# Decoder block on eight cores: one fp32 projection becomes row panels in split fp32r, with a six-slot weight ring

## The chip, the cores and the metric

One Trainium2 chip, eight cores in two dies (cores 0 to 3 and 4 to 7). All cores run the same program; core c owns 128 of the 1024 rows and carries the 128 rows before them as a halo. The metric is the device time of the slowest core in microseconds (us). Inside a core, TensorE (PE) multiplies, ScalarE (ACT) and VectorE (DVE) do elementwise work, GpSimd (POOL) does four small products, and SyncE (SP) issues the loads of the weights.

## The reference, cut to what matters

```python
x = x + 0.5 * swiglu(rms_norm(x), ...)              # FFN 1, width 2816
h = rms_norm(x);  p = h @ w_in
gb, gc, vc = jnp.split(p[..., :3072], 3, axis=-1)   # B, C, v of the convolution
q, k, v = ...                                       # 16 query heads, 2 key/value heads
y_conv = (gb * causal_depthwise_conv(gc * vc, conv_w)) @ w_conv_out
y_attn = sliding_window_attention(rms(q), rms(k), v, sinks) @ w_attn_out
g = sigmoid(h @ w_branch_gate + b).reshape(B, S, 2, 1024)
x = x + (g[:, :, 0] * y_conv + g[:, :, 1] * y_attn) @ w_out
x = x + 0.5 * swiglu(rms_norm(x), ...)              # FFN 2
```

All of it is float32, and so are the weights (some 108 MB for each core to read).

## The kernel before

**Weights as a stream.** All weights are cut into 206 pieces of 128x1024 float32, in the order of use; two pieces make a slab of 1 MB, and one DMA of SP loads one slab. `raw` has RAW = 8 slabs. From slab S_MORE = 69 on there are MORE = 2 more slabs, in memory that the attention has freed by then. SP issues the slabs in order (L304); slab s waits until both pieces of the slab that had its place are free (`raw_free`, L240).

**Two ways to multiply.** A *split* piece is first taken apart: ACT rounds it to fp32r (`w_hi`, L624), DVE subtracts (`w_lo`, L909), and PE makes three matmuls of 512 columns for each tile of 128 weight rows: activation hi by `w_hi` (L334), activation lo by `w_hi` (L335), activation hi by `w_lo` (L338). Six matmuls make a piece where 128 rows of the core are wanted. Its `raw` place is free when DVE has split it. The parts lie in a ring of RING = 5 slots; ACT is AHEAD = 4 pieces ahead of PE in program order and DVE 3, each waiting for the multiply of the piece that had the slot. A *whole* piece (`whole`, L87) is multiplied as it lies, in float32 (L358), and its `raw` place is free when PE has multiplied it.

**Stages and pieces.** FFN 1 up 0 to 43, FFN 1 down 44 to 65, queries 66 to 73, keys and values (KV) 74 and 75, then the mixed stage from CONVP = 76: for each channel tile m of eight, `PLAN` (L52) has C, v, gate, B, gate. C, v and B are whole pieces: the weight tile stands still, and 130 columns of `h32` (transposed rows with a halo of two) move, 8 matmuls a piece. The gates are split pieces (row panels of 512 columns in bank 7, four pieces to a panel). Then W_conv_out (YC, pieces 116 to 123, whole, 2 matmuls of 512 columns each), W_attn_out (YA, 124 to 131), W_out (OUTP, 132 to 139), FFN 2 up (UP2, 140 to 183) and down (184 to 205), all split.

**Work around the mixed stage.** For each m, DVE makes u = C * v (`conv_u`), ACT the first tap and DVE the others (`conv_taps`), and DVE multiplies by B. Attention comes in four groups at fixed pieces: PE `scores`, DVE `maximum`, ACT `exps`, POOL normalises `prob`, PE `turn_probs` and `weigh`. Each engine runs a list that is written out by hand, piece by piece; nothing overtakes on an engine. Borders between stages hold row norms: squares on ACT, the chain of small operations of `rsqrt` on DVE, `x_half` (L1007: adding a stage's result to x) and transposes of x on PE (`turn_x2`).

## Time and profile before

| | us |
|---|---|
| Median of three runs (429.23 to 429.71) | 429.49 |
| The profiled execution | 428.55 |
| Its span on the slowest core, core 6 | 426.8 |
| Spans of the other cores | 425.3 to 425.9 |
| PE busy on core 6 | 418.1 |
| DVE busy | 296.4 |
| ACT busy | 257.1 |

Between span and time of the profiled execution lie 1.75 us. In the timeline a row has start, duration, engine, line, operation, names, shapes and count; a bracket has the engine's idle time before it and what ended it. Ends of matmuls are modelled, so the distance of starts is the measure of what one costs. A float32 matmul leaves two records: x16 on L358 is eight matmuls.

### The profile page before, as it was taken

The numbers are of one execution on the slowest core, as the hardware profiler recorded it, in microseconds if no ns is written. First come the engines' busy times: TensorE is split into PE (matmuls) and PEld (weight loads), VectorE is DVE, ScalarE is ACT, GpSimd is POOL, SyncE is SP. The second block draws the span as 40 slices with busy tenths as digits, with TensorE's granted clock in tenths as the row PEclk, the third lists the DMA queues.
The fourth block names the chain that finished last, engine by engine and source line by source line (L and its number), as shares of the span: only waits on it lengthen the run. The fifth ranks groups of instructions, "written<-read, shape, count | busy, mean of one in ns | idle before, by whom it ended". The sixth has DMA issues, their size and how long they took to land.

```text
span 426.8 us, 5794 instructions; the slowest of 8 cores (425.3 to 426.8 us)
## 1 busy us (share of the span) xinstructions
PE 418.1 (98%) x2093; PEld 346.2 (81%) x2093; DVE 296.4 (69%) x432; ACT 257.1 (60%) x372; POOL 8.3 (2%) x9
## 2 busy tenths in 40 slices
PE   7989999999999999999999999999999999999996
PEld 5768888888888888888899999996587788888885
DVE  2759555555555545546778688674899899999974
ACT  4657444554455335536956543555578998888862
POOL 0000000000000000000000110110000000000000
PEclk9999999999999999999999999999999999999999
DMA  8999998555456455554879999878999999999980
GB/s 220 310 340 347 336 346 285 175 170 178 181 194 221 182 203 195 187 198 144 217 258 293 306 296 271 293 240 273 293 319 337 351 339 345 345 346 340 313 313 30
DMA packets 16445, 112.35 MB, mean 263 GB/s; under 512 B 1952, under 2 KB 1952, under 8 KB 3488
## 3 DMA queue, kind: packets, MB, share of 16 engines
q1 hardware_dynamic: 15984, 110.89, 77.4%
q10 hardware_dynamic: 432, 1.08, 1.5%
q8 instruction: 17, 0.28, 0.3%
q14 instruction: 12, 0.10, 0.1%
HBM read 111.44 MB, written 0.52 MB: 262 GB/s over the span
## 4 chain that ended last, share of the span: by engine, by line
PE 93%; DVE 2%; DMA 2%; ACT 2%; issue 1%; SPq 0%; ACTq 0%; DVEq 0%
PE bank L334 25%; PE bank L338 25%; PE bank L335 25%; PE bank L358 13%; PE bank L372 3%; DMA raw<-w_pieces 2%; PE bank L502 1%; DVE w_lo L909 1%; ACT h L735 1%; DVE h L917 1%; DVE x L1007 0%; ACT w_hi L624 0%; PE bank L479 0%; PE bank L478 0%; ACT h L627 0%
## 5 line engine op out<-in xcount | busy, mean ns | idle before, releaser
L909 DVE TENSOR_TENSOR w_lo<-raw,w_hi 128x1024 fp32r<-128x1024 f32 x158 | 190.6, 1232 | 45.5 <-ACT w_hi L624 44.0
L624 ACT ACTIVATE w_hi<-raw 128x1024 fp32r<-128x1024 f32 x154 | 160.6, 1058 | 91.3 <-PE bank L338 83.4
L334 PE MATMUL bank<-w_hi,h 128*128 128x512 f32 (+1 forms) x328 | 129.2, 396 | 3.2 <-ACT w_hi L624 1.7
L335 PE MATMUL bank<-w_hi,h 128*128 128x512 f32 (+1 forms) x328 | 125.7, 385 | 0.0
L338 PE MATMUL bank<-w_lo,h 128*128 128x512 f32 (+1 forms) x328 | 92.0, 386 | 0.3 <-DVE w_lo L909 0.3
L334 PEld LDWEIGHTS bank<-w_hi,h 128*128 128x128 f32 x328 | 61.6, 188 | 16.4 <-DVE h L917 2.4
L338 PEld LDWEIGHTS bank<-w_lo,h 128*128 128x128 f32 x328 | 60.2, 188 | 14.4 <-DVE w_lo L909 2.1
L335 PEld LDWEIGHTS bank<-w_hi,h 128*128 128x128 f32 x328 | 61.7, 188 | 10.9
L334 PE MATMUL bank<-w_hi,g_hi 128*128 128x512 f32 x164 | 64.8, 395 | 0.0
L335 PE MATMUL bank<-w_hi,g_lo 128*128 128x512 f32 x164 | 63.9, 389 | 0.0
L338 PE MATMUL bank<-w_lo,g_hi 128*128 128x512 f32 x164 | 47.0, 389 | 0.0
L358 PEld LDWEIGHTS bank<-h,raw 128*128 128x128 f32 x384 | 45.4, 190 | 1.1
L358 PE MATMUL bank<-h,raw 128*128 128x130 f32 x384 | 45.9, 274 | 0.0
L335 PEld LDWEIGHTS bank<-w_hi,g_lo 128*128 128x128 f32 x164 | 30.8, 188 | 6.4 <-issue 0.2
L338 PEld LDWEIGHTS bank<-w_lo,g_hi 128*128 128x128 f32 x164 | 30.8, 188 | 6.4
L334 PEld LDWEIGHTS bank<-w_hi,g_hi 128*128 128x128 f32 x164 | 30.8, 188 | 6.4 <-issue 0.2
L974 DVE SCALAR_TENSOR_TENSOR hid<-bank,rs,sil 128x256 f32<-128x256 f32 x33 | 14.9, 479 | 15.4 <-ACT sil L654 15.3
L982 DVE TENSOR_TENSOR g_lo<-bank,g_hi 128x512 fp32r<-128x512 f32 (+1 forms) x22 | 12.2, 554 | 18.5 <-ACT g_hi L661 18.4
L654 ACT ACTIVATE sil<-bank,rs 128x256 f32<-128x256 f32 x33 | 14.4, 470 | 17.0 <-PE bank L338 14.5
L909 DVE TENSOR_TENSOR w_lo<-more,w_hi 128x1024 fp32r<-128x1024 f32 x16 | 18.9, 1216 | 0.1
L624 ACT ACTIVATE w_hi<-more 128x1024 fp32r<-128x1024 f32 x16 | 16.9, 1061 | 3.0 <-PE bank L338 2.4
L793 ACT ACTIVATE cv<-cv,vec 128x128 f32<-128x128 f32 x8 | 3.2, 401 | 20.0 <-DVE cv L1105 20.0
(114 smaller groups left out, 245.7 us busy)
## 6 DMA issues: line engine op xcount, KB each, us to landing
raw<-w_slabs SPq DMA_DIRECT2D x93, 1024.0 KB, 9.8
more<-w_slabs SPq DMA_DIRECT2D x8, 1024.0 KB, 19.8
raw<-w_pieces SPq DMA_DIRECT2D x3, 768.0 KB, 10.0
x<-x_rows SPq DMA_DIRECT2D x2, 512.0 KB, 20.8
x<-biases ACTq DMA_DIRECT2D x2, 512.0 KB, 8.6
raw<-first SPq DMA_DIRECT2D x2, 384.0 KB, 4.2
out<-x SPq DMA_DIRECT2D x2, 256.0 KB, 4.8
cst<-table SPq DMA_DIRECT2D x1, 256.0 KB, 21.0
```

The source lines that it names most:

```text
L334: pe.matmul(dst, hi, w_hi[:, slot, cols], start=first, stop=False)
L335: pe.matmul(dst, lo, w_hi[:, slot, cols], start=False, stop=False)
L338: last = pe.matmul(dst, hi, w_lo[:, slot, cols], start=False, stop=stop)
L358: last = pe.matmul(dst, stationary, moving, start=first, stop=stop)
L372: return pe.transpose(dst, src, ident)
L502: last = pe.matmul(bank[:, 4, :], val[:, b, kv * P:(kv + 1) * P], probs[:, PT0 + b * N:PT0 + (b + 1) * N], start=b == 0 and probs is g2_hi ...
L624: nc.scalar.activation(w_hi[:, ring(p), :], raw_piece(p), ACT.Copy).then_inc(hi_made, 1)
L654: nc.scalar.activation(sil[:, c % 2, b * HC:(b + 1) * HC], src, ACT.Silu, scale=rs[:, stage, own:own + 1]).then_inc(silu_done, 1)
L735: nc.scalar.activation(h32[:, k, :], bank[:, 6 - k // 4 * 2 + k % 4 // 2, k % 2 * 256 + P - HALO:(k % 2 + 1) * 256], ACT.Copy, scale=vec[: ...
L909: nc.vector.tensor_tensor(lo, raw_piece(p), hi, ALU.subtract).then_inc(lo_made, 1)
L974: nc.vector.scalar_tensor_tensor(out=hid[:, c % 2, b * HC:(b + 1) * HC], in0=src, scalar=rs[:, stage, own:own + 1], in1=sil[:, c % 2, b * ...
L982: nc.vector.tensor_tensor(lo[:, start:start + w], bank[:, 4 + c % 2, 0:w], hi[:, start:start + w].bitcast(F32), ALU.subtract).then_inc(hid ...
```

## The change

- B becomes two row panels of 512 columns, four split pieces each, into bank 7: three fp32r matmuls for each weight tile as the gates have. ACT copies a panel out (`b_rows`), PE turns it to channels by four transposes (`turn_b`, bank 6), DVE multiplies 128x512 at once (`times_b`), twice instead of eight products of 128x128. `PLAN` puts the panels of B and of the gates between the pairs C, v.
- The first four pieces of W_conv_out (c 0 and 1, k 0 to 3) are split; so are their activations (`conv_hi` on ACT, `conv_lo` on DVE, 128x512). The other four stay whole.
- RING is 6 and AHEAD 5, paid for by scratch tiles that go into `prob` and `y32`. S_MORE becomes 70.
- Border before the mixed stage: `kv_sums`, the root and `norm_keys` come earlier, KV starts after four of eight tiles of `h32`. Border to FFN 2: the second `x_half` comes before a split instead of after one, squares and row factors two pieces later.
- SILU_AT and the first squares move by one piece, as AHEAD does.

```diff
-for _m in range(KT):
-    PLAN += [("C", _m), ("v", _m), ("gate", 2 * _m), ("B", _m), ("gate", 2 * _m + 1)]
+_panels = [("B", i) for i in range(4)] + [("gate", i) for i in range(4)] + [("B", i) for i in range(4, 8)]
+_panels += [("gate", i) for i in range(4, 16)]
+for _m, _n in enumerate((4, 2, 2, 4, 4, 2, 2, 4)):
+    PLAN += [("C", _m), ("v", _m)] + _panels[:_n]
+    _panels = _panels[_n:]
...
-RING = 5
+RING = 6
...
-        return PLAN[p - CONVP][0] != "gate"
-    return YC <= p < YA
+        return PLAN[p - CONVP][0] in ("C", "v")
+    return YC + PPC <= p < YA
...
+B_READ_AT = {AT["B", PPC * c + PPC - 1] + 1: c for c in range(2)}
+B_TURN_AT = {p + 2: c for p, c in B_READ_AT.items()}
...
+            def turn_b(c):
+                pe.wait_ge(b_read, c + 1)
+                if c:
+                    pe.wait_ge(y_ready, c)
+                for t in range(4):
+                    last = turn(bank[:, 6, t * P:(t + 1) * P], b_cols[:, t * P:(t + 1) * P])
+                last.then_inc(b_turned, 1)
...
-                if c == 0:
-                    pe.wait_ge(y_ready, k0 + 2)
+                if kk == 0:
+                    if i == 0:
+                        pe.wait_ge(y_split, 1)
+                    panel_piece(YC + i, k0, [((3, 6)[c], 1)], KT,
+                                lambda k, b: (g_lo[:, N + k * P:N + (k + 1) * P], g_lo[:, k * P:(k + 1) * P]))
+                    continue
...
+            def b_rows(c):
+                act.wait_ge(multiplied, AT["B", PPC * c + PPC - 1] + 1)
+                if c:
+                    act.wait_ge(b_turned, c)
+                nc.scalar.activation(b_cols, bank[:, 7, :], ACT.Copy).then_inc(b_read, 1)
+
+            def conv_hi():
+                act.wait_ge(y_ready, 1)
+                nc.scalar.activation(g_lo[:, N:2 * N], y32[:, 0:N], ACT.Copy).then_inc(y_hi, 1)
...
-                dve.wait_ge(multiplied, AT["B", m] + 1)
-                nc.vector.tensor_tensor(y32[:, m * P:(m + 1) * P], bank[:, 6, HALO:CONV], y, ALU.mult)\
-                  .then_inc(y_ready, 1)
+            def times_b(c):
+                dve.wait_ge(b_turned, c + 1)
+                y = y32[:, c * N:(c + 1) * N]
+                nc.vector.tensor_tensor(y, bank[:, 6, :], y, ALU.mult).then_inc(y_ready, 1)
...
                 if i == 2 * PPC - 1:
                     for k in range(4):
                         h2_lo(k)
+                    x_half(1, 1, bank[:, 1, :], 1.0, UP2).then_inc(x_made, 1)
                 weights(p)
...
-                if i == 0:
-                    x_half(1, 1, bank[:, 1, :], 1.0, UP2).then_inc(x_made, 1)
```

PE at W_conv_out, before. L372 is `turn_probs` of the last attention group, L358 the whole pieces (y is `y32`), L502 `weigh`, L334 the first matmul of W_attn_out:

```order
L372 MATMUL bank<-cst,prob 128x128 x8
L358 MATMUL bank<-raw,y 128x512 x6
L502 MATMUL bank<-g_hi,val 128x512
L502 MATMUL bank<-g_lo,val 128x512
L502 MATMUL bank<-g_hi,val 128x512
L502 MATMUL bank<-g_lo,val 128x512
L358 MATMUL bank<-raw,y 128x512 x10
L334 MATMUL bank<-w_hi,g_hi 128x512
```

After (L344, L345 and L348 are the three matmuls of a split piece, L514 is `weigh`), from the last of the four split pieces on:

```order
L344 MATMUL bank<-w_hi,g_lo 128x512
L345 MATMUL bank<-w_hi,g_lo 128x512
L344 MATMUL bank<-w_hi,g_lo 128x512
L345 MATMUL bank<-w_hi,g_lo 128x512
L348 MATMUL bank<-w_lo,g_lo 128x512 x2
L368 MATMUL bank<-raw,y 128x512 x8
L344 MATMUL bank<-w_hi,g_hi 128x512
```

Sixteen float32 matmuls have become eight, and four pieces of six fp32r matmuls stand ahead of them.

DVE at the border to FFN 2, before (L1007 is `x_half`, L917 the low part of the normed rows, L909 a split):

```order
L1007 SCALAR_TENSOR_TENSOR x<-bank,x 128x512
L909 TENSOR_TENSOR w_lo<-more,w_hi 128x1024
L917 SCALAR_TENSOR_TENSOR h<-bank,vec,h 128x128 x4
L909 TENSOR_TENSOR w_lo<-raw,w_hi 128x1024
L1007 SCALAR_TENSOR_TENSOR x<-bank,x 128x512
L909 TENSOR_TENSOR w_lo<-raw,w_hi 128x1024
```

After (L1050, L960 and L952 are the same three):

```order
L1050 SCALAR_TENSOR_TENSOR x<-bank,x 128x512
L952 TENSOR_TENSOR w_lo<-more,w_hi 128x1024
L960 SCALAR_TENSOR_TENSOR h<-bank,vec,h 128x128 x4
L1050 SCALAR_TENSOR_TENSOR x<-bank,x 128x512
L952 TENSOR_TENSOR w_lo<-more,w_hi 128x1024
```

The second `x_half` stands in front of a split that it followed before.

ACT after the change, where the second panel of B is read (L855 reads the attention's result, L839 and L842 are `exps` of group 1, L652 a split, L828 `b_rows`, L832 `conv_hi`); before, a split alone followed the `exps`:

```order
L855 ACTIVATE g_hi<-bank 64x512
L839 ACTIVATE prob,den<-prob,shift,qk_rs 128x256 x4
L842 ACTIVATE esink<-esink 128x4
L652 ACTIVATE w_hi<-raw 128x1024
L828 ACTIVATE hid<-bank 128x512
L832 ACTIVATE g_lo<-y 128x512
```

The copy that PE's `turn_b` waits for stands behind five activations of the attention and one split.

## Rows read from the trace of the kernel before

**Rows 1.** The page: span, and busy time of each engine

```profile
span 426.8 us, 5794 instructions; the slowest of 8 cores (425.3 to 426.8 us)
PE 418.1 (98%) x2093; PEld 346.2 (81%) x2093; DVE 296.4 (69%) x432; ACT 257.1 (60%) x372; POOL 8.3 (2%) x9
```

**Rows 2.** Spans of the cores and granted clock: the second slowest

```profile
core 7: 425.9 us, clock 1.000
```

**Rows 3.** Waits of PE: line waited for, total, times, longest

```profile
PE bank L334 <- ACT w_hi L624: 1.7, 1, 1.7
...
PE bank L372 <- DVE x L1007: 0.6, 1, 0.6
PE bank L338 <- DVE w_lo L909: 0.3, 1, 0.3
```

**Rows 4.** Timeline of PE: start and duration; a split piece, then a B piece

```profile
205.05 0.39 PE L334 MATMUL bank<-w_hi,h 128*128 128x512 f32 x1
...
206.41 0.39 PE L334 MATMUL bank<-w_hi,h 128*128 128x512 f32 x1
...
237.98 1.95 PE L358 MATMUL bank<-h,raw 128*128 128x130 f32 x16
...
240.00 0.40 PE L335 MATMUL bank<-w_hi,h 128*128 128x512 f32 x1
```

**Rows 5.** Timeline of PE: W_conv_out's first matmul, W_attn_out's second

```profile
291.01 5.32 PE L358 MATMUL bank<-raw,y 128*128 128x512 f32 x12
...
305.90 0.39 PE L335 MATMUL bank<-w_hi,g_lo 128*128 128x512 f32 x1
```

**Rows 6.** Timeline of PE: four transposes and the second matmul behind them

```profile
313.87 0.60 PE L372 MATMUL bank<-cst,hid 128*128 128x128 f32 x4
...
314.54 0.39 PE L335 MATMUL bank<-w_hi,g_lo 128*128 128x512 f32 x1
```

**Rows 7.** Timeline of PE: the borders before KV and in FFN 2

```profile
207.09 0.39 PE L335 MATMUL bank<-w_hi,h 128*128 128x512 f32 x1
207.81 0.73 PE L338 MATMUL bank<-w_lo,h 128*128 128x512 f32 x2 [0.33 <-DVE w_lo L909]
...
331.36 0.66 PE L372 MATMUL bank<-cst,x 128*128 128x128 f32 x4 [0.58 <-DVE x L1007]
```

**Rows 8.** Timeline of DVE: the second x_half of FFN 2's border

```profile
330.62 0.68 DVE L1007 SCALAR_TENSOR_TENSOR x<-bank,x 128x512 f32<-128x512 f32 x1
```

**Rows 9.** Groups by line: operation, count, busy us and mean ns

```profile
L909 DVE TENSOR_TENSOR w_lo<-raw,w_hi 128x1024 fp32r<-128x1024 f32 x158 | 190.6, 1232 | 45.5 <-ACT w_hi L624 44.0
...
L1115 DVE TENSOR_TENSOR y<-bank,cv 128x128 f32<-128x128 f32 x8 | 2.3, 291 | 0.3
```

**Rows 10.** Stretches: length, busy of PE, PEld, DVE, ACT, POOL; clock, DMA share, GB/s

```profile
222.00:299.40 77.40, 77.40 (x531) 68.70 (x530) 55.14 (x141) 41.17 (x82) 7.58 (x4) 1.00 0.90 285
...
340.00:400.00 60.00, 60.00 (x276) 49.27 (x275) 58.31 (x67) 52.56 (x66) 0.00 (x0) 1.00 0.99 341
```

**Rows 11.** Timelines of POOL and DVE: one normalisation and the split beside it

```profile
239.06 1.90 POOL L315 TENSOR_TENSOR prob<-prob,rden 128x1024 f32<-128x1024 f32 x1 [237.80 <-DVE rden L1146]
...
239.85 2.19 DVE L909 TENSOR_TENSOR w_lo<-raw,w_hi 128x1024 fp32r<-128x1024 f32 x1 [0.86 <-ACT w_hi L624]
```

**Rows 12.** Timelines of PE and ACT: end of scores 1, end of exps 1

```profile
246.57 0.40 PE L334 MATMUL bank<-w_hi,h 128*128 128x512 f32 x1
...
253.71 0.19 ACT L804 ACTIVATE esink<-esink 128x4 f32<-128x4 f32 x1
```

**Rows 13.** Timelines of SP, ACT and PE: first extra slabs, the last but one slab

```profile
302.86 0.90 SPq L304 DMA_DIRECT2D more<-w_slabs  x2
...
414.72 2.01 ACT L624 ACTIVATE w_hi<-raw 128x1024 fp32r<-128x1024 f32 x2 [2.27 <-DMA raw<-w_slabs]
417.18 2.01 ACT L624 ACTIVATE w_hi<-raw 128x1024 fp32r<-128x1024 f32 x2 [0.45 <-DMA raw<-w_slabs]
...
417.93 0.39 PE L334 MATMUL bank<-w_hi,g_hi 128*128 128x512 f32 x1
```

More of the change, by code:

```diff
@@ L70 @@
 WARM = 11
-SILU_AT = {PPC * (c + 1): c for c in range(CHUNKS - 1)}
+SILU_AT = {PPC * (c + 1) - (c == 0): c for c in range(CHUNKS - 1)}
 TURN1_AT = {PPC * (c + 1) + (5 if c == 0 else 3): c for c in range(CHUNKS - 1)}
@@ L104 @@
 CONV_AT = {AT["v", m]: m for m in range(KT)}
-TAPS_AT = {AT["B", m]: m for m in range(KT)}
+B_READ_AT = {AT["B", PPC * c + PPC - 1] + 1: c for c in range(2)}
+B_TURN_AT = {p + 2: c for p, c in B_READ_AT.items()}
+B_MULT_AT = {AT["v", 4 * c + 3] + 3: c for c in range(2)}
 GATE_AT = {AT["gate", PPC * c + PPC - 1] + 1: c for c in range(4)}
@@ L514, in between @@
                     weigh(WEIGH_AT[p])
+                if p in B_TURN_AT:
+                    turn_b(B_TURN_AT[p])
+            def turn_b(c):
[5 more added lines that the diff above has]
+                last.then_inc(b_turned, 1)
             def channels(p, kind, m):
-                b = {"C": 2, "v": 3, "B": 6}[kind]
+                b = {"C": 2, "v": 3}[kind]
                 if m == 0:
-                    pe.wait_ge(*((v_ready, 1) if kind == "B" else (q_squared, 2)))
-                elif kind == "B":
-                    pe.wait_ge(y_ready, m)
+                    pe.wait_ge(q_squared, 2)
                 else:
@@ L533, in _ @@
                     turn_keys()
-                if kind == "gate":
-                    if i == 0:
+                if kind in ("B", "gate"):
+                    if (kind, i) == ("B", 0):
                         pe.wait_ge(v_ready, 1)
+                    elif kind == "gate" and i in (0, PPC):
+                        pe.wait_ge(b_read, 1 + i // PPC)
                     elif i % PPC == 0:
@@ L677, in _ @@
                                      ACT.Copy).then_inc(tile_rounded, 1)
+            for p in range(2 * HEAD, AHEAD):
+                split_hi(p)
             for p in range(UP1, DOWN1):
@@ L682, in _ @@
                 split_hi(p + AHEAD)
-                if p == PPC - 1:
+                if p == 2 * PPC - 1 - AHEAD:
                     for b in range(2):
@@ L849, in _ @@
                     tap0(CONV_AT[p - 1])
+                if p in B_READ_AT:
+                    b_rows(B_READ_AT[p])
+                if p - 2 in B_MULT_AT and B_MULT_AT[p - 2] == 0:
+                    conv_hi()
                 attention(p)
@@ L879, in _ @@
                 if i == 1:
[L880 removed]
                     for k in range(4, KT):
                         h2_hi(k)
+                if i == 2:
+                    x_squares(2, 1, 1, 6)
+                if i == 3:
                     square_root(3, 1)
@@ L1218, in _ @@
                     conv_u(CONV_AT[p - 1])
-                if p - 1 in TAPS_AT:
-                    conv_taps(TAPS_AT[p - 1])
+                if p - 2 in CONV_AT:
+                    conv_taps(CONV_AT[p - 2])
+                if p in B_MULT_AT:
+                    times_b(B_MULT_AT[p])
+                if p - 4 in B_MULT_AT and B_MULT_AT[p - 4] == 0:
+                    conv_lo()
                 if p in GATE_AT:
@@ L1301 @@
     w_in = a["w_in"][0]
-    gb, gc, vc = (tiles(w_in[:, i * D:(i + 1) * D], P) for i in range(3))
+    gc, vc = (tiles(w_in[:, i * D:(i + 1) * D], P) for i in (1, 2))
     wq, wkv = w_in[:, 3 * D:4 * D][:, order], w_in[:, 4 * D:]
-    mixed = {"B": by_panel(gb), "C": by_panel(gc), "v": by_panel(vc),
+    mixed = {"B": by_panel(tiles(w_in[:, :D], N)), "C": by_panel(gc), "v": by_panel(vc),
              "gate": by_panel(tiles(a["w_branch_gate"][0], N))}
```

40 lines of the change are left out of this document (20 added, 20 removed).

## The prediction

> **What bounds the kernel now.** I read the page's busy times first, then the waits of PE, the stretches, and last the timelines at the places that the change touches. PE is busy for 418.1 of 426.8 us, and its waits in the program's course are short: 1.7 us for a rounded weight in the second chunk of FFN 1, 0.6 us for `x_half`, 0.3 us for a split [rows 1, 3]. From 222 to 299.4 us PE has no idle at all, nor from 340 to 400 us, at a granted clock of 1.00, which is the level of 2.4 GHz [rows 10]. So what sets the end is the sum of PE's matmuls, and the change wins what it takes from that sum, as long as three others keep up: DVE, busy 55.1 of 77.4 us in the mixed stage and 58.3 of 60 us in FFN 2; ACT's list; and the DMA, which runs at 341 GB/s with all engines busy (share 0.99) from 340 to 400 us [rows 10], and for which ACT waits 2.27 and 0.45 us at the end without PE noticing [rows 13]. Core 6 is 0.9 us longer than the next core [rows 2]. I make the sum on it.
>
> **B as row panels.** A split piece costs PE 206.41 - 205.05 = 1.36 us, six matmuls at 0.227 [rows 4]. A B piece stands between the start at 237.98 and the second matmul of the next piece at 240.00: 2.02 less one pitch of 0.23 is 1.79 us, the change of data type included [rows 4]. Eight of them: 8 x (1.79 - 1.36) = **-3.4 us**. The two `turn_b` are new. Four transposes and what follows take 314.54 - 313.87 - 0.23 = 0.44 us [rows 6], so 2 x 0.44 = **+0.9 us**. All of this lies on PE's path, since PE has no idle there.
>
> **W_conv_out.** From its first matmul to the second of W_attn_out it is 305.90 - 291.01 = 14.89 us; less one pitch of 0.23 and four matmuls of `weigh` at 0.23, 13.7 us for 16 float32 matmuls of 512 columns, 0.86 each [rows 5]. A whole piece is 1.72, a split one 1.36: 4 x 0.36 = **-1.4 us**. The four pieces that stay whole change nothing.
>
> **The waits that are added.** `turn_b` waits for ACT's copy of bank 7, and behind `turn_b` in PE's list stand the first gate pieces, the scores, everything. The second panel is the tight one. In PE's new list, from the end of scores 1 to `turn_b` stand three split pieces, `weigh` 0 and the pair C, v: 3 x 1.36 + 0.9 + 2 x 1.79 = 8.6 us. In ACT's list the copy stands behind `exps` of group 1 and a split. Before, the last of these `exps` ended 253.90 - 246.57 = 7.3 us after the end of scores 1 [rows 12]; a split of 1.0 (two take 2.01 [rows 13]) and a copy of 128x512, for which I take the 0.7 of DVE's operation of that size [rows 8], make 9.0, so PE waits 0.4 to 0.5 us. Of the first panel, with four activations on the keys ahead of its copy, I take 0.1. Together **+0.6 us**; the bounds are 0, if ACT gets there early, and 2.6 if two more splits stand ahead of the copy by then.
>
> **DVE and ACT must carry 12 more splits.** In the 77.4 us up to 299.4 DVE is idle for 22.3 [rows 10]. It gets 12 x 1.23 = 14.8 us of splits, loses eight products of 0.29 (2.3) [rows 9] and gets three operations of 128x512 at 0.68 (2.0) [rows 8]: 14.5 more. PE meanwhile needs 3.4 - 0.9 + 1.4 - 0.6 = 3.3 us less. 22.3 - 14.5 - 3.3 = 4.5 us stay. I cost it at nothing: a list that falls behind loses its waits first, since most of DVE's idle is waiting for splits of ACT (44.0 of 45.5 us ahead of L909 [rows 9]), and the ring gives one piece more of lead. ACT has 36 us free there and needs some 15. If that cover goes, it is the rival on the slow side below. Both release `raw` places earlier for the 12 pieces.
>
> **The borders.** Before KV the pair on L338 starts 0.72 us after the matmul ahead of it instead of 0.23, for a split that stands behind the row factors in DVE's list [rows 7]; with AHEAD 5 one split more stands ahead of them: **-0.5 us**. In FFN 2 PE waits 0.58 us for `x_half`, which starts at 330.62 behind a split [rows 7, 8]; moved ahead of that split of 1.23 it ends before PE asks: **-0.6 us**; the split behind it is late by 0.7, and the sixth slot covers that. Between nothing and these two sums (1.1) lies the range of both. The 1.7 us in FFN 1 stay: SILU_AT and AHEAD move together, so squares, factors, `silu` and the split of piece 8 stand in the same order on ACT and DVE, and the wait is ended by the same slab. It is on core 6 alone and may hit another core in the next run; no gain is counted.
>
> **The DMA at the end.** SP issues slabs 69 and 70 at 302.86 [rows 13]; with 68 just issued and 67 under way some 35.4 slabs then take until the last wait ends at 417.16, 3.23 us a slab. After, slab 69 has no extra place (S_MORE is 70) and waits for W_conv_out's last piece, at about 305.6 - 3.8 = 301.8 us; but 67 has landed by then, since its place is freed by a split and not by a multiply, and 68 is half in. 34.45 slabs x 3.23 = 111.3, so the last lands at 413.1, 4.0 us earlier. PE needs piece 202 4.4 us earlier than at 417.93. Before, its low part is ready at 414.72 + 1.0 + 1.23 = 416.95 against 418.83, when PE has done four matmuls: 1.9 us of margin [rows 13]. 1.9 + 4.0 - 4.4 = 1.5 stay. The DMA costs nothing, but not by far.
>
> That is a place for a rule. The rows show 341 GB/s a core with all cores loading [rows 10]. The Trainium skill, DMA: Bandwidth & Descriptors, Specifications, gives about 358 GB/s as the HBM limit for one core. By that figure a slab takes 2.93 us, and the last of 34.45 would land at 402.7 us, far ahead of PE. The trace does not get there, so the chance of the tail below stands.
>
> **Sum.** -3.4 + 0.9 - 1.4 + 0.6 - 0.5 - 0.6 = -4.4 us. The profiled execution takes 428.55 us (1.75 around its span), so 424.15; it is 0.94 below the median of 429.49, which gives **425.1 us**.
>
> **Rivals.** (1) The small waits don't go, or new ones come: the borders give nothing (+1.1), or the copies of B cost their 2.6 (+2.0), or both: 426.2 to 428.2. For it: every list grows by a split at the borders too, and ACT's chain through the attention is long. Against: DVE's 4.5 us of reserve.
> (2) The DMA tail. If the train of slabs starts no earlier than before, PE can gain but its margin of 1.9 us: 427.6; if it comes half way (2.0), 425.6. For it: share 0.99 and the waits at the end. Against: slab 68 does wait for PE's sixth piece of W_conv_out, which comes earlier.
> (3) Slower than before: DVE becomes the bound of the mixed stage. Its place is the list from the first B panel to W_conv_out. If of its 22.3 us of waiting more than 4.5 are chains that remain (root to keys, `exps` to inverse, v to u), each further one is a wait of PE. From 4.5 + 4.4 = 8.9 on the change loses; if half remain, 11.2, PE waits 6.7 us: 431.8. For it: beside a normalisation of 1.90 us on POOL a split took 2.19 instead of 1.23 [rows 9, 11]. Against: waits of a late engine vanish.
> The row on the split beside POOL has a rule: the Trainium skill, GPSIMD Engine Reference, Specifications, says that GpSimd shares its SBUF interfaces with VectorE instructions that have two SBUF inputs, as a split has; the trace agrees. By it each of the four normalisations can stretch one split by 0.96 us, 3.8 in all and partly in the 55.14 already; it eats reserve and does not reverse the sum.
> (4) The change does less than it says: if the float32 B pieces' 1.79 us were mostly the change of type, which now falls on fewer borders, the sum is the same; but if DVE's and ACT's extra work just fills what PE gives, the time stays at 429.5.
>
> **Chances.** Forecast (424.0 to 426.0) 0.58; rival 1 0.20; rival 2 (425.6 to 427.6) 0.12; rival 3 0.06; rival 4 0.04. The range from 424.0 to 427.6 takes the forecast, the tail and two thirds of rival 1, some 0.83; its lower end is the sum without the added waits (424.5) less the scatter of 0.5 that the runs show. A measurement of this kernel tells some 0.2% (0.9 us) from no change. Faster by more: 0.89 (the first three, less a little); within: 0.04; slower: 0.07.
>
> **What would show it.** PE's busy time falls by 3 to 4 us, and L358's rows of 130 columns from 384 to 256; a `turn_b` waits under 1 us for the copy; no PE wait before KV and none for `x_half`; DVE's busy share of the mixed stage goes from 0.71 to about 0.94; the last wait of ACT for a slab ends at about 413. It is wrong if PE's waits for `w_lo` or `w_hi` add up to over 1 us between 222 and 300 us, or if the last pieces wait for a slab.

## The result and the profile after

The changed kernel takes **427.43 us** (median; the kernel before, timed beside it, 428.86). The ratio is **0.9964, 95% interval 0.9952 to 0.9976**: 1.4 us faster, where 3.7 (425.1 against 428.86) to 4.4 were forecast. Timed again beside the kernel before, on other occasions, the ratio was 0.9950 (0.9933 to 0.9967) and 0.9943 (0.9924 to 0.9963), up to 2.3 us of gain. The direction is right; a third of the size is there at the first timing and some half at the others. The time lies inside the range. (All ratios are of executions with the full granted clock on both dies; the others, one of seven here, take up to some 60 us more.)

The page of the changed kernel: the lines of [rows 1] first, then PE's group of 130 columns:

```profile
span 425.9 us, 5687 instructions; the slowest of 8 cores (423.3 to 425.9 us)
PE 416.3 (98%) x2029; PEld 343.4 (81%) x2029; DVE 311.2 (73%) x439; ACT 267.7 (63%) x387; POOL 8.3 (2%) x9
...
L368 PE MATMUL bank<-h,raw 128*128 128x130 f32 x256 | 30.3, 274 | 0.0
```

The change does what it says: 256 matmuls of 130 columns are left of 384. PE's busy time falls by 1.8 us (3 to 4 were forecast), but its idle time in the program's course grew. Against [rows 3], the waits of PE on the slowest core (line waited for, total, times, longest):

```profile
PE bank L344 <- DVE h L960: 2.0, 2, 1.3
PE bank L354 <- POOL k_lo L329: 1.3, 1, 1.3
PE bank L382 <- ACT hid L828: 1.2, 2, 0.8
PE bank L344 <- DVE val L1117: 0.6, 1, 0.6
PE bank L344 <- ACT w_hi L652: 0.5, 2, 0.4
PE bank L344 <- DVE sil L1228: 0.4, 1, 0.4
```

The third, fourth and sixth lines are new, and so is the fifth, which stands at the very end (412.79 and 416.52 us). The first two are of the first 12 us. The two stretches of [rows 10] again, columns as there:

```profile
222.00:299.40 77.40, 75.70 (x475) 66.12 (x474) 68.84 (x141) 54.80 (x98) 7.58 (x4) 1.00 0.96 277
340.00:400.00 60.00, 59.97 (x275) 49.05 (x274) 55.35 (x63) 48.26 (x64) 0.00 (x0) 1.00 1.00 334
```

PE had no idle in the first stretch before and has 1.7 us now; DVE's share went from 0.71 to 0.89. To place the difference I take the start of the first matmul of each stage (us; before, the same to 0.2 us on all cores of both its profiles; the end is the core's last instruction; W_attn_out is the stage that some expectations call W_branch_out):

```
                              before    changed, core 3 / core 1
first C to W_attn_out         89.7      89.3   ("mixed stage")
W_attn_out to FFN 2 UP        23.9      23.9
FFN 2 UP to DOWN 2            64.0      63.0 / 62.9
DOWN 2 to the end             33.6      33.6 / 35.8
```

The first row hardly moved (-0.4 instead of -3.3). The border in FFN 2 gave 1.0. The border before KV has no wait left; the last matmul ahead of it and the first C piece, before (core 6) and after (core 1):

```profile
207.09 0.39 PE L335 MATMUL bank<-w_hi,h 128*128 128x512 f32 x1
215.56 3.74 PE L358 MATMUL bank<-h,raw 128*128 128x130 f32 x32
```

```profile
206.45 0.39 PE L345 MATMUL bank<-w_hi,h 128*128 128x512 f32 x1
206.68 0.62 PE L348 MATMUL bank<-w_lo,h 128*128 128x512 f32 x2
213.98 3.75 PE L368 MATMUL bank<-h,raw 128*128 128x130 f32 x32
```

That is 8.47 and 7.53 us: the border gave 0.9. On core 1 of both kernels the first C piece nevertheless moved by 0.4 only (214.42 to 213.98), because the changed kernel came to this border 0.5 us late, by waits for DVE's `h` in its first 12 us (2.0 against 0.7). In the later profiles of both kernels (e13, e16) the start is equal, so this loss is not shown to be the change's.

The last row is as before on core 3 and 2.2 us longer on core 1, the slowest: that core waits for weights again. I call a core undisturbed where its last slab is not late. Such cores gained 2.0 us (425.3 to 423.3): 0.9 and 1.0 at the borders and 0.4 in the mixed stage, less the start. The slowest core gave part of it back. Two causes, then, for two losses; the experiments take them one after the other.

### The profile page after: what moved, and what is told of

Same layout as the page of the kernel before. It is cut to its first block, busy times and chain, and to the rows that moved or that the text cites. A ratio compares the mean times of both kernels' runs of the same rounds, so it can differ in the third digit from the quotient of the medians.

```text
span 425.9 us, 5687 instructions; the slowest of 8 cores (423.3 to 425.9 us)
## 1 busy us (share of the span) xinstructions
PE 416.3 (98%) x2029; PEld 343.4 (81%) x2029; DVE 311.2 (73%) x439; ACT 267.7 (63%) x387; POOL 8.3 (2%) x9
## 4 chain that ended last, share of the span: by engine, by line
PE 69%; DVE 12%; DMA 9%; ACT 6%; issue 3%; SPq 0%; ACTq 0%; DVEq 0%
PE bank L348 21%; PE bank L344 21%; PE bank L345 21%; DMA more<-w_slabs 7%; DVE w_lo L952 6%; PE bank L382 3%; PE bank L368 2%; DMA raw<-w_pieces 2%; ACT w_hi L652 2%; ACT prob L839 1%; DVE prob L1179 1%; DVE y L1152 1%; DVE g_lo L1200 1%; PE bank L514 1%; ACT h L765 0%
## 5 line engine op out<-in xcount | busy, mean ns | idle before, releaser
L952 DVE TENSOR_TENSOR w_lo<-raw,w_hi 128x1024 fp32r<-128x1024 f32 x170 | 205.5, 1237 | 42.8 <-ACT w_hi L652 42.0
L652 ACT ACTIVATE w_hi<-raw 128x1024 fp32r<-128x1024 f32 x166 | 172.1, 1059 | 94.5 <-PE bank L348 77.5
L344 PE MATMUL bank<-w_hi,h 128*128 128x512 f32 (+1 forms) x344 | 135.3, 395 | 3.0 <-DVE h L960 2.0
L345 PE MATMUL bank<-w_hi,h 128*128 128x512 f32 (+1 forms) x344 | 131.9, 385 | 0.0
L348 PE MATMUL bank<-w_lo,h 128*128 128x512 f32 (+1 forms) x344 | 96.6, 386 | 0.0
L344 PEld LDWEIGHTS bank<-w_hi,h 128*128 128x128 f32 x344 | 64.8, 188 | 17.1 <-DVE h L960 3.5
L348 PEld LDWEIGHTS bank<-w_lo,h 128*128 128x128 f32 x344 | 63.5, 188 | 13.9 <-DVE w_lo L952 0.9
L345 PEld LDWEIGHTS bank<-w_hi,h 128*128 128x128 f32 x344 | 64.8, 188 | 11.6
L345 PE MATMUL bank<-w_hi,g_lo 128*128 128x512 f32 x172 | 67.1, 390 | 0.0
L344 PE MATMUL bank<-w_hi,g_hi 128*128 128x512 f32 x164 | 65.1, 397 | 0.5 <-ACT w_hi L652 0.5
L348 PE MATMUL bank<-w_lo,g_hi 128*128 128x512 f32 x164 | 47.3, 391 | 0.1
L345 PEld LDWEIGHTS bank<-w_hi,g_lo 128*128 128x128 f32 x172 | 32.3, 188 | 6.7 <-issue 0.2
L344 PEld LDWEIGHTS bank<-w_hi,g_hi 128*128 128x128 f32 x164 | 30.8, 188 | 7.8 <-ACT w_hi L652 1.4
L348 PEld LDWEIGHTS bank<-w_lo,g_hi 128*128 128x128 f32 x164 | 30.6, 188 | 7.5 <-DVE w_lo L952 1.2
L368 PEld LDWEIGHTS bank<-h,raw 128*128 128x128 f32 x256 | 30.0, 190 | 0.7
L368 PE MATMUL bank<-h,raw 128*128 128x130 f32 x256 | 30.3, 274 | 0.0
L652 ACT ACTIVATE w_hi<-more 128x1024 fp32r<-128x1024 f32 x16 | 16.6, 1057 | 6.3 <-DMA more<-w_slabs 5.1
L952 DVE TENSOR_TENSOR w_lo<-more,w_hi 128x1024 fp32r<-128x1024 f32 x16 | 18.8, 1218 | 1.9 <-ACT w_hi L652 1.9
L382 PE MATMUL bank<-cst,hid 128*128 128x128 f32 x82 | 13.3, 273 | 1.2 <-ACT hid L828 1.2
```

The costliest lines, as they stand in the source:

```text
L344: pe.matmul(dst, hi, w_hi[:, slot, cols], start=first, stop=False)
L345: pe.matmul(dst, lo, w_hi[:, slot, cols], start=False, stop=False)
L348: last = pe.matmul(dst, hi, w_lo[:, slot, cols], start=False, stop=stop)
L368: last = pe.matmul(dst, stationary, moving, start=first, stop=stop)
L382: return pe.transpose(dst, src, ident)
L652: nc.scalar.activation(w_hi[:, ring(p), :], raw_piece(p), ACT.Copy).then_inc(hi_made, 1)
```

## Where TensorE waits now

The timeline of PE in the changed kernel at the new waits (start, duration; idle and releaser in brackets):

```profile
218.35 0.50 PE L344 MATMUL bank<-w_hi,h 128*128 128x512 f32 x1 [0.62 <-DVE val L1117]
...
228.28 0.55 PE L382 MATMUL bank<-cst,hid 128*128 128x128 f32 x3 [0.39 <-ACT hid L828]
...
243.84 0.50 PE L344 MATMUL bank<-w_hi,h 128*128 128x512 f32 x1 [0.40 <-DVE sil L1228]
...
255.80 0.66 PE L382 MATMUL bank<-cst,hid 128*128 128x128 f32 x4 [0.77 <-ACT hid L828]
...
294.38 0.50 PE L514 MATMUL bank<-g_hi,val 128*128 128x512 f32 x1
294.71 0.40 PE L514 MATMUL bank<-g_lo,val 128*128 128x512 f32 x1
```

They are: the first B piece for `v_ready`; the first `turn_b` for ACT's copy; B piece 4 for `gate_read` (bank 7 is handed from the first gate panel to the second B panel); the second `turn_b`; and the last `weigh` for the low parts of the probabilities (0.15 us). A wait costs PE more than its idle. The matmul that waited also delays the next one, which starts 0.33 instead of 0.23 us behind it (the last two rows). I therefore count three distances of starts, the first of them from the matmul ahead of the wait, and take off what the same three are where nothing waits. So measured, the five cost 0.89, 0.60, 0.67, 0.98 and 0.43 us, **3.6 us** in all for 2.3 us of idle.

What PE waits for is each time an operation that has a split ahead of it in its engine's list. DVE ahead of 218.35 and of 243.84:

```profile
216.44 1.22 DVE L952 TENSOR_TENSOR w_lo<-raw,w_hi 128x1024 fp32r<-128x1024 f32 x1
217.69 0.61 DVE L1117 SCALAR_TENSOR_TENSOR val<-bank,rs,val 128x128 fp32r<-128x128 f32 x2
...
238.73 2.48 DVE L952 TENSOR_TENSOR w_lo<-raw,w_hi 128x1024 fp32r<-128x1024 f32 x1 [0.57 <-ACT w_hi L652]
241.13 0.73 DVE L1152 SCALAR_TENSOR_TENSOR y<-cv,vec,y 128x128 f32<-128x128 f32 x2
241.89 1.23 DVE L952 TENSOR_TENSOR w_lo<-raw,w_hi 128x1024 fp32r<-128x1024 f32 x1
243.04 0.74 DVE L1228 SCALAR_TENSOR_TENSOR sil<-bank,rs,x 128x512 f32<-128x512 f32 x1
```

ACT ahead of the second `turn_b`, and PE at the end of scores 1 (246.28), as in [rows 12]:

```profile
251.78 0.60 ACT L839 ACTIVATE prob<-prob,shift,qk_rs 128x256 f32<-128x256 f32 x1 [1.05 <-DVE esink L1188]
...
254.13 0.19 ACT L842 ACTIVATE esink<-esink 128x4 f32<-128x4 f32 x1
254.23 1.04 ACT L652 ACTIVATE w_hi<-raw 128x1024 fp32r<-128x1024 f32 x1
255.18 0.57 ACT L828 ACTIVATE hid<-bank 128x512 f32<-128x512 f32 x1
```

## Experiments, first series: the parts one at a time

All kernels are timed beside the kernel before on the same chip. **Theory A**: the panels' saving was handed back by the new waits, the borders and W_conv_out gave theirs. **Theory B**: the mixed stage is held by the arrival of weights, so that no saving on PE shows in it.

The changed kernel again:

> The changed kernel again, as the yardstick of the three partial versions on the same chip. Both theories expect 427.4 us (ratio 0.9964). In the profile: first C piece to first W_branch_out piece 89.3 us, UP 2 to DOWN 2 63 to 64, DOWN 2 to the end 30 us on the undisturbed cores and up to 32.2 on the slowest.

Only the ring and the borders; B and W_conv_out whole:

```diff
-_panels = [("B", i) for i in range(4)] + ...
+for _m in range(KT):
+    PLAN += [("C", _m), ("v", _m), ("gate", 2 * _m), ("B", _m), ("gate", 2 * _m + 1)]
...
-        return PLAN[p - CONVP][0] in ("C", "v")
-    return YC + PPC <= p < YA
+        return PLAN[p - CONVP][0] != "gate"
+    return YC <= p < YA
```

> B and W_conv_out whole as before; only the sixth slot for split weights and the two borders are left of the change. Theory A (the work that TensorE no longer has was handed back in new waits of the mixed stage, and the borders gave a gain of their own): the mixed stage keeps its 89.7 us, the borders give 1.0 to 1.1, so the time is about 0.3 to 0.5 us above the changed kernel's: 427.7 to 428.1. Theory B (the mixed stage is held by the rate of arrival of the weights, so that no cut of TensorE's work in it can show): the same time as the changed kernel to 0.2 us, and in the two next kernels too. My forecast's own sum would have 428.3 (1.1 us for the borders).

B as panels, W_conv_out whole:

```diff
-    return YC + PPC <= p < YA
+    return YC <= p < YA
```

> B as two row panels, ring and borders as in the change, but W_conv_out whole as before. Theory A: TensorE's work falls by 3.4 - 0.9 = 2.5 us, and the five waits that came with the panels (v_ready, two for ACT's copy of the panel, one for a gate panel, one for weigh) take 2.8 to 3.1 of it back; mixed stage 89.7 to 90.3 us, the time 427.8 to 428.5, no better than ring and borders alone. Theory B: equal to ring and borders alone to 0.2 us, with PE waits for slabs instead. The forecast's sum: 2.4 us better than ring and borders minus 0.5 of waits, 426.4.

W_conv_out's four pieces split, B whole (against e2):

```diff
-    return YC <= p < YA
+    return YC + PPC <= p < YA
```

> The first four W_conv_out pieces and their activations split, ring and borders as in the change, B whole as before. Theory A: TensorE's work falls by 1.4 us and only the splits beside it can take something back (0 to 0.3): mixed stage 88.4 to 88.7 us, the time 426.3 to 427.0, that is faster than the changed kernel by 0.4 to 1 us. Theory B: as ring and borders alone to 0.2 us. If both B panels and this one gain their sums (2.5 and 1.4), the fault is in their combination.

Measured (before beside them: 429.07 us). "Waits" is what PE's waits in the mixed stage cost, measured as above, "rest" the stage less these, which is PE's own work:

```
                      us       ratio (95%)              mixed stage  waits  rest
e1 changed again      426.86   0.9950 (0.9933-0.9967)   89.3         3.6    85.7
e2 ring, borders      428.15   0.9977 (0.9966-0.9989)   89.7         0      89.7
e3 + B panels         428.73   0.9994 (0.9980-1.0009)   90.2         3.1    87.1
e4 + W_conv_out split 426.40   0.9942 (0.9927-0.9958)   88.3         0      88.3
```

The stage's ends in e3 and e4, core 0 (first C piece, first piece behind W_conv_out):

```profile
213.77 0.61 PE L368 MATMUL bank<-h,raw 128*128 128x130 f32 x4
...
303.98 0.80 PE L344 MATMUL bank<-w_hi,g_hi 128*128 128x512 f32 x1
```

```profile
213.60 0.84 PE L364 MATMUL bank<-h,raw 128*128 128x130 f32 x6
...
301.91 0.79 PE L340 MATMUL bank<-w_hi,g_hi 128*128 128x512 f32 x1
```

Theory B falls: e4 shows the whole 1.4 us of its pieces. Theory A holds. The panels make PE's own work 2.6 us shorter, as the forecast had it (2.5), and bring 3.1 us of waits, so that B as panels alone **loses** 0.5 us of stage time; in the time it comes out 0.6 us above e2, with intervals that overlap. And e4, which leaves the panels out, is as fast as the whole change or a little faster. With the panels the W_conv_out split gives 0.9 of its 1.4 us; the last `weigh`, which now waits, takes the rest (0.4). The ring and the borders (e2) take 1.9 us out of PE's course (0.9 and 1.0, as above), of which the time shows 0.9: e2's cores have the latest slabs of the study, up to 36.8 us from DOWN 2 to the end. (The 30 us that some expectations give for this last stage is not the table's measure, by which it is 33.6 at least.)

## Second and third series: can the waits be mended?

e5 is the kernel before again, with a profile, for the rate of its slabs.

> The kernel before, once more with a profile, to tell whether the slower arrival of the last slabs (slab 71 to slab 102 in 95 to 96 us before, 97 to 98 in every changed kernel) is the change's or differs from chip to chip. Theory A (the change's: the queue is full without a pause from the end of the mixed stage on): 95 to 96 us again. Theory B (the chip, or the run): 97 us or more. Stage times 89.7, 23.9, 64.0 and 30 us again.

Slab 71 to slab 102 took 95.7 to 97.3 us on its eight cores, between the two theories' figures, and 94.8 to 98.3 in the changed kernels of this occasion and the next. In e1 to e4 it was 96.2 to 101.2. So the slow rate of the first series is not the change's alone (theory B); how fast the kernel before was on that occasion, no profile shows.

e6 moves three operations ahead of the split that they stood behind:

```diff
+                if p in B_READ_AT:
+                    b_rows(B_READ_AT[p])
                 split_hi(p + AHEAD)
...
                     kv_sums()
+                    v_lo_part()
+                if p in GATE_AT and p < YC:
+                    gate(GATE_AT[p])
                 weights(p)
```

> The changed kernel with its small waits mended: ScalarE copies the B panel before it converts the weights of that piece, VectorE makes the low part of v before the weights of the first C piece, and turns to a finished gate panel before the weights. Theory A (the waits took back what the panels save): TensorE's waits for the B panels' copies, for v and for the gate panel (0.57 + 0.39 + 0.40 + 0.76 with 0.15 to 0.17 of extra start each, 2.4 us) go, the mixed stage falls from 89.3 to 87.0 to 87.5 us and the span of an undisturbed core from 423.3 to 421.2 to 421.6. The slowest core is then the one whose last slab lands last: slab 67 lands at 304.5 or somewhat earlier and 35 slabs follow at 3.2 us, 416.5, and 8.3 us follow on it, so that the time falls by less, to 426.0 to 426.6. Theory B (VectorE is full, so a wait that goes comes back elsewhere, at the weights of the next piece): mixed stage 88.8 to 89.5, time as the changed kernel's.

e7 adds an early request for slabs 68 and 69, e8 is e4 with it:

```diff
-S_MORE = (max(WEIGH_AT) + AHEAD) // 2 + RAW
+S_MORE = 68
```

> The same, with slabs 68 and 69 loaded into the place of the keys right after the last weigh, instead of waiting for a slot of the ring (the changed kernel asks for slab 68 at 300.4 and for slab 69 at 303.8 us). Theory A (the end of the slowest core is the arrival of the last slab, which is set by where the unbroken train of slabs begins and its 3.2 us a slab): it helps only as far as the DMA engines were short of requests before 308 us; their share of the 290 to 310 us stretch is already 0.99 to 1.00, so 0 to 0.3 us, the time equal to the kernel without it. Theory B (the late issue of slabs 68 and 69, 2 to 2.5 us later than in the kernel before, made the tail): last slab 2 us earlier, the time 1 to 2 us less than without it.

> The version with only the W_conv_out pieces split, with the same early load of slabs 68 and 69. There slab 68 lands 2.9 to 4.8 us after slab 67, so up to 1.5 us of the engines is free: Theory A: last slab 0.5 to 1.3 us earlier, time 425.7 to 426.3 instead of 426.4. Theory B: 2 us earlier, time 425.0 or less, where TensorE's own floor stands (422.4 of span).

Measured, before 427.62 us: e6 **424.93** (0.9933, 0.9919 to 0.9947), e7 424.67 (0.9929, 0.9916 to 0.9942), e8 424.26 (0.9921, 0.9908 to 0.9934). Three of e6's waits went, 2.1 us with their start, but the mixed stage fell only from 89.3 to 88.9: my 87.0 to 87.5 was wrong, and theory B's 88.8 to 89.5 holds, as the time left the old places and turned up at others. (Its time, that of the changed kernel, can't be judged: that kernel was not timed on this occasion.) PE's waits in e6:

```profile
PE bank L514 <- DVE g_lo L1200: 0.8, 1, 0.8
PE bank L382 <- ACT hid L828: 0.8, 1, 0.8
```

The last `weigh` waits 0.8 us instead of 0.15: PE gets there earlier, DVE does not. With a short new one at scores 0, these cost 2.4 us. Three more are too short to leave PE idle, but PE's weight loads show them (core 0):

```profile
222.06 0.30 PEld L348 LDWEIGHTS bank<-w_lo,h 128*128 128x128 f32 x2 [0.38 <-DVE w_lo L952]
241.88 0.19 PEld L344 LDWEIGHTS bank<-w_hi,h 128*128 128x128 f32 x1 [0.19 <-DVE sil L1228]
247.21 0.19 PEld L514 LDWEIGHTS bank<-g_hi,val 128*128 128x128 f32 x1 [0.38 <-DVE g_lo L1200]
```

The matmuls there come 0.2 us late each. With them 3.1 us are waits, and 85.8 are left, as in e1.

e7 and e8, asking for slabs 68 and 69 early, land their last slab at 409.2 to 412.2 us (e6 at 411.1 to 414.5); e7's time is e6's to 0.3 us, as theory A of that edit had it. e8's lies in theory B's range, but its partner e4 is of another occasion; the pair on one occasion is e9 and e10, below.

e11 then turns B one piece later (`B_TURN_AT = {p + 3: c ...}`) and lets DVE take the last gate panel after the last low part:

```diff
-                if p in GATE_AT and p >= YC:
-                    gate(GATE_AT[p])
                 attention(p)
+                if p - 1 in GATE_AT and p > YC:
+                    gate(GATE_AT[p - 1])
```

> The version with only the W_conv_out pieces split (B whole), again, as the partner of the next one on the same chip, since the rate at which the last slabs arrive differs a little from run to run. Theory A (the end of the slowest core is the arrival of the last slab): undisturbed cores 422.4 us, slowest 423.4 to 424.6, ratio to before 0.994. Stage times 88.3, 23.9, 63.0.

> The same with slabs 68 and 69 asked for right after the last weigh (about 294 instead of 299.4 and 302.9 us). Theory A (the train of the last slabs has a pause of up to 1.5 us before slab 68 that this closes, and the last landing sets the slowest core): the last slab of each core lands 0.5 to 1.5 us earlier and the ratio falls from 0.994 to 0.992. Theory B (the arrival rate of the chip alone made the difference): both equal to 0.1%.

> The changed kernel with the small waits mended as before, and two more edits: TensorE turns each B panel one piece later, and VectorE takes the last gate panel after the low part of the last probabilities. Theory A (what the panels save comes out once no new wait stands in its place): against the earlier mending the wait for ScalarE's copy (0.77 and 0.16 of start) and that of the last weigh (0.82 and 0.16) go, the mixed stage falls from 88.9 to 87.0 to 87.3 us, and an undisturbed core to 420.7 to 421.2; the slowest core is held by the last slab (landing 411 to 415 us, 8.0 to 8.3 more), 421.5 to 423.5, ratio 0.990 to 0.992. Theory B (VectorE is full and the wait comes back for a third time): 88.7 to 89.0, ratio 0.993.

> The same with the early load of slabs 68 and 69. Theory A: TensorE's side as in the one without it, last landing earlier by 0.3 to 1 us, ratio lower by 0 to 0.002: 0.989 to 0.991, the fastest kernel of the study. Theory B (only TensorE's side counts): equal to the one without it.

```
(before 427.79 us)     us       ratio (95%)              mixed stage
e9  = e4 again         424.56   0.9916 (0.9901-0.9931)   88.3
e10 = e4, 68/69 early  424.25   0.9911 (0.9896-0.9925)   88.3
e11 mended twice       424.36   0.9921 (0.9905-0.9937)   88.4
e12 = e11, 68/69 early 424.45   0.9922 (0.9906-0.9938)   88.4
```

Again a half: PE's waits in e11, core 0:

```profile
PE bank L344 <- ACT hid L828: 0.8, 1, 0.8
PE bank L490 <- DVE k_lo L1134: 0.6, 1, 0.6
PE bank L514 <- DVE g_lo L1200: 0.2, 1, 0.2
```

The wait for the second copy did not go. Only its waiter changed, from the transposes (L382) to the gate piece (L344), which needs bank 7: turning later was no cure, since the hand-over of the bank waits for the same copy. Nor was the split ahead of that copy the whole cause. In e6 and e11 the copy stands ahead of the split and directly behind `exps` 1, and these start only after 1.56 us of waiting for DVE, whose maxima stand behind the low parts of the probabilities, a split and `times_b`. And scores 0 wait 0.6 us for `k_lo`: on ACT the first copy now stands ahead of `k_hi`, from which DVE makes it.

Waits with idle cost 2.3 us, and one without 0.25 us (at 221.64), so the rest is 85.8. The measured 88.4 lies between the two theories (87.0 to 87.3 and 88.7 to 89.0). So even the mended panels only draw level with leaving B alone (88.4 against 88.3). The best kernels of the study are e8 to e12, all 0.8 to 0.9% faster than before and not to be told apart. e4 and e9, the same source, read 0.9942 and 0.9916, which says how much a ratio depends on the occasion. e4's is the simplest source, and beside the changed kernel it was 426.40 against 426.86, with intervals that overlap.

## The slowest core: arrival of the last slabs

ACT's last splits on core 1 and then on core 3 of the changed kernel, as in [rows 13]; in brackets the idle before them and what ended it:

```profile
415.41 2.01 ACT L652 ACTIVATE w_hi<-more 128x1024 fp32r<-128x1024 f32 x2 [1.73 <-DMA more<-w_slabs]
417.92 2.01 ACT L652 ACTIVATE w_hi<-raw 128x1024 fp32r<-128x1024 f32 x2 [0.49 <-DMA raw<-w_slabs]
...
414.49 2.01 ACT L652 ACTIVATE w_hi<-raw 128x1024 fp32r<-128x1024 f32 x2 [0.41 <-DMA raw<-w_slabs]
```

Their spans are 425.9 and 423.3 us. In the profiles up to e16 a core on which the last slab lands more than some 26 us after the start of DOWN 2 ends 7.7 to 8.4 us after that landing (25 of 144 cores: core 1 here lands at 417.89 and ends at 425.88, core 1 of e2 lands at 419.61 and ends at 427.39); on the other 119 DOWN 2 to the end is 33.6 to 34.1. Of the 25, 24 are of the changed kernel's first profile and of e1 to e4.

In the kernel before DOWN 2 starts 2 us later, and its latest slab, 417.16 on core 6, came 24.0 us behind that start: it cost nothing. The row of the slabs was not moved ahead by the change. Slab 67 is asked for 5 us earlier,

```profile
292.55 0.33 SPq L314 DMA_DIRECT2D raw<-w_slabs  x1
```

but lands at 304.70, where it landed in the kernel before on the same core at 304.56, and from there on slabs come without a pause, 35 in 110 to 113 us. Slab 58 lands at 269.14, and slab 59, asked for at 268.41, only at 278.95: 9.8 us later, against 3.6 in the kernel before. Two things coincide there. With the panels SP's requests come in bunches, because C and v slabs are given back by PE's multiplying, and the engines run dry. Share of the DMA engines from 262 to 270 us in 40 slices:

```profile
DMA  7998897959787969839949679876423003911579
```

And ACT's load of the second bias (512 KB), asked for at 251.9 before, is now asked for at 267.28 and lands at 274.10, between the two slabs. What each of the two costs was not tried.

e4, whose B pieces alternate with the gates as before and whose bias load is at 252.0, has no such hole (slab 59 lands 3.1 us after 58 on core 1) and gets slab 67 in at 302.0 to 302.9. But the hole does not make the tail. e2 has none and has the latest last slab of all (419.61), e4 has none and is late on five cores, while e6 to e12 and e15 are late on no core, with the hole or without. What separates them, as far as the profiles show, is the occasion and its rate of slabs.

Whether asking earlier helps: e10 against e9, e12 against e11 and e15 against e13 land their last slab 1 to 2 us earlier (409.3 to 412.0 against 411.2 to 413.5 in the first pair), with times that are equal within their intervals, since on those occasions hardly a core was late. Theory A of those runs, that the landing moves, holds; the gain in time was not there to be had.

To price the tail, e14 and e16 load only half of four slabs of FFN 2, in the changed kernel and in the one before (their products use stale halves):

```diff
+                part = PIECE if s in (80, 84, 88, 92) else 2 * PIECE
-                sp.dma_start(raw_slab(s), slabs[s - HEAD]).then_inc(...)
+                sp.dma_start(raw_slab(s)[:, 0:part], slabs[s - HEAD][:, 0:part]).then_inc(...)
```

> The changed kernel, yardstick of the next two on the same chip. Its slowest core is 1 to 2.5 us over its fastest where the last slab lands later than 415.3 us; ratio to before 0.995 to 0.9965.

> The changed kernel, but of slabs 80, 84, 88 and 92 only the first half is loaded (the other half of each keeps old weights), which takes two slabs' bytes out of the stream. Theory A (the slowest core of the changed kernel ends 8.0 us after its last slab's landing, and no weight is late for anything else): the last slab lands about 6.4 us earlier, 408 to 411, the stage from DOWN 2 to the end is 33.6 us on every core, and the time is the changed kernel's less 0.7 to 1.5 us, ratio 0.992 to 0.9935. Theory B (the arrival of slabs costs nothing, the slowest core is slow by its start): the time of the changed kernel to 0.2 us.

> The changed kernel with slabs 68 and 69 asked for right after the last weigh and nothing else altered. Theory A: the last slab lands 1 to 2 us earlier (as between the two W_conv_out versions), so that half or all of what the lightened kernel gains is had with the full stream: 0.4 to 1.3 us under the changed kernel. Theory B (the stream is unbroken before 308 us, so that asking earlier moves nothing): equal to the changed kernel.

> The kernel before with the same four half loads. Theory A (before, TensorE was late enough for its last slab): 0 to 0.4 us under the kernel before, ratio 0.999 to 1.0, so that the tail is new with the change. Theory B (before had the same tail): 0.7 us or more under before.

Measured, before 427.73 us: e13 (changed) **425.42** (0.9943, 0.9924 to 0.9963), e14 0.9950 (0.9930 to 0.9969), e15 425.24 (0.9939, 0.9924 to 0.9953), e16 427.55 (1.0001, 0.9991 to 1.0012). In its profiled execution seven of e13's eight cores needed 33.6 to 33.8 us from DOWN 2 on and one 34.1, so there was nothing to win, and the changed kernel shows what it gains without a tail: 2.3 us, of 1.0 and 0.9 us at the borders and 0.4 in the mixed stage. The gains of 1.4 and 2.2 us stem from occasions with late slabs; as chips and occasions differ, their distance from 2.3 is no measured price of the tail. e14 missed its expectation: its last slabs landed at 411.9 to 414.6 us, not 408 to 411, and its ratio is not below e13's. e16 against the kernel before is equal, as expected, and says as little.

Last, two half slabs more in the stream of both kernels, to make slabs late on purpose:

```diff
+                if s in (80, 96):
+                    ...
+                    sp.dma_start(h32[...][:, 0:PIECE], slabs[s - HEAD][:, 0:PIECE]).then_inc(...)
```

> The changed kernel with two loads more in the stream: after slab 80 and after slab 96 half a slab is loaded once more, into a buffer that is dead by then, so that the last slab lands later and nothing else changes. Theory A (a core ends 8.0 us after its last slab, once that lands more than 25.7 us behind the start of DOWN 2, as on 20 and more cores of the runs so far): by bytes the two loads take 3.2 us of the stream, but half slabs of 4 KB a row were no more than 0.4 us cheaper each than whole ones in the lightened kernel, so up to 6; the last slab lands at 416.5 to 420 us, the span of each such core is its landing and 8.0, the time 426.5 to 430, that is 1 to 4.5 us over the changed kernel's 425.4. Theory B (nothing but TensorE's own work sets the end): unchanged, 425.4.

> The kernel before with the same two loads. DOWN 2 starts 2.0 us later there (391.7 against 389.6), so the last slab may land 2 us later before a core waits. Theory A: same landings as the changed kernel with the two loads, hence an end within 0.5 us of it: of the changed kernel's gain of 2.3 us little is left where the stream is late. Its own loss against the kernel before is smaller, 0 to 2.5 us. Theory B: unchanged, 427.7, and 2.3 us above the other.

These settle nothing: in all their runs (481.98 and 485.83 us), and in those of the kernel before beside them (486.5 us), TensorE's granted clock was 0.82 to 0.85 on one die or both, and in their profiles the last slab landed 15 to 20 us after the start of DOWN 2, not 26, so that it could not be late. That a late last slab costs the slowest core time thus rests on the rule of landing and end read from the profiles, not on a run that made it late.

## Why the prediction was wrong in size, step by step

- **What bounds the kernel**: right. It is PE's sum, and where e4 shortens it without new waits, the stage follows to 0.1 us.
- **B as row panels, -3.4 and +0.9**: right. PE's own work fell by 2.6 us from e2 to e3, forecast 2.5.
- **W_conv_out, -1.4**: right, 1.4 in e4. It was 0.9 in the changed kernel, for the reason of the next step.
- **The waits that are added, +0.6: the step that failed.** Measured 3.6. I counted only the new wait of `turn_b`, found the second one in the right place (asked for 8.75 us after the end of scores 1, forecast 8.6; the copy ended 9.47 after, forecast 9.0, because `exps` 1 itself waited 1.05 us for DVE and ended 8.0 instead of 7.3 us after the scores), and took the idle (0.77) alone as its price (0.98). I did not ask who else reads bank 7 or meets an engine earlier: `v_ready`, which the first B piece now needs where C, v and a gate piece had stood; `gate_read`; the last `weigh`. Rival 1 had "new ones come", named copies of B up to 2.6 us, and had 0.20; its time, 426.2 to 428.2, holds the result.
- **DVE and ACT at nothing**: wrong. The sum was about right, 8.6 us idle left of 77.4 where 4.5 were forecast and PE lost 1.7. But the reserve is no cover: every new wait is for an operation that stands in order behind a split and what follows it, one behind a split of 2.48 us beside a normalisation of POOL.

```profile
238.24 1.90 POOL L325 TENSOR_TENSOR prob<-prob,rden 128x1024 f32<-128x1024 f32 x1 [236.97 <-DVE rden L1194]
```

  The Trainium skill, GPSIMD Engine Reference, Specifications, says that GpSimd shares its SBUF interfaces with VectorE's instructions of two SBUF inputs. The trace agrees: the split beside this one takes 2.48 us, twice its 1.23. "Waits of a late engine vanish" spoke of DVE's own waits; those of PE came instead. Rival 3 had the mechanism, but at 3.6 and not 6.7 us, so it did not turn the sign.
- **The border before KV, -0.5**: mis-sized, 0.9. The pair on L338 had 0.49 us over the pitch, as I took it; the matmul behind it lost 0.11 more, and the first two of the KV pieces 0.33. **The border in FFN 2, -0.6**: measured 1.0. The wait's idle of 0.58 was right, its price was not: start to start 0.74 over the pitch, and two matmuls afterwards 0.11 each. So the borders gave 1.9 us where 1.1 were forecast, and that the result lies as near the forecast as it does is luck to this extent: without the tail, -2.6 - 1.4 + 3.6 - 0.9 - 1.0 = -2.3 us is what the parts measured, and what e13 shows.
- **The DMA tail at nothing**: wrong on the slowest core. "67 has landed by then" is the step that failed: it was asked for at 292.55 and landed at 304.70, not before 301.8. The rate was right: 35 slabs at 3.23 us from 304.70 end at 417.8. The last slab was to land at 413.1 and landed at 414.5 to 417.9, on an occasion with slow slabs (e13: 412.7 to 415.2). What was seen right is the margin's smallness, and rival 2, the train that starts no earlier, is what happened. Both rivals came together, and I had costed them as alternatives.
- **The rate of the slabs**: as rows had it, 334 GB/s in the full stretch here and 341 before. The Trainium skill, DMA: Bandwidth & Descriptors, Specifications, gives about 358 GB/s as the HBM limit for one core. By neither stretch was it reached.
- **The signs of being wrong**: one came, the last pieces wait for a slab (0.5 us on core 1). The other did not: PE's new waits up to 300 us are for copies, a gate and low parts of the attention, not for `w_hi` or `w_lo`.

## What to carry to other kernels

Work taken from the bounding engine is worth its sum only if no engine that feeds it has a long operation in order ahead of a hand-over: list, for each moved step, every semaphore that the bounding engine meets earlier than before, and add 0.2 to 0.3 us to each wait's idle (taking a wait away gives as much more). Before a large re-ordering, price the parts one by one: here four pieces split, a deeper ring and two borders gave all of the gain, and the rest cost as much as it saved. Ask of every stream that ran unhindered at its rate whether its end can come forward too, and look at the slowest core, not at the typical one.

## What the runs showed of the hardware

- **Half a slab takes most of a whole one's time.** From the landing of slab 79 to that of slab 93, with four halves among them in e14, it took 42.2 to 43.8 us there and 42.6 to 44.2 in e13: some 0.3 us saved a half, by the medians, not 1.6. (In e16 it was 41.1 to 43.7 on seven cores, but 37.1 on one.) A half slab has as many rows, of 4 instead of 8 KB, read from memory with a gap between rows. The stretch 350 to 370 us of e13 and of e14 (core 1):

```profile
350.00:370.00 20.00, 20.00 (x92) 16.46 (x91) 20.00 (x24) 17.24 (x22) 0.00 (x0) 1.00 1.00 345
```

```profile
350.00:370.00 20.00, 20.00 (x92) 16.45 (x92) 20.00 (x25) 17.25 (x21) 0.00 (x0) 1.00 0.98 294
```

  The engines are as busy and move 15% less. Whether rows, gaps or the neighbour core set this was not tried.
- **A wait of PE costs more than its idle**: 0.62, 0.39, 0.40, 0.77 and 0.15 us of idle cost 0.89, 0.60, 0.67, 0.98 and 0.43 us in the list above, and a wait that leaves no idle at all still costs 0.2 us (e6).
- **The slabs' rate varies, PE's stages don't.** The lengths of the mixed stage and of FFN 2 up agree to 0.1 us on nearly all cores (five of 144 are 0.2 to 1.0 us longer in FFN 2 up); the rate of the slabs does not, and differs by some 2% between occasions, which over the 97 us from slab 71 to slab 102 is as much as the gain looked for.
